# Two experts of a pair in blocks of six pieces instead of two, and a scatter matrix of zeros and ones

### Which function is being tuned?

```python
def swiglu(h, wg, wu, wd):
    return (jax.nn.silu(h @ wg) * (h @ wu)) @ wd

def moe_ffn(h, router, wg, wu, wd):          # D_MODEL 1024, 8 experts, D_FF_EXPERT 3584, float32
    logits = jnp.einsum('bld,de->ble', h, router).astype(jnp.float32)
    top_v, top_i = lax.top_k(logits, TOP_K)  # TOP_K 2
    w = jax.nn.softmax(top_v, axis=-1)
    comb = jnp.sum(jax.nn.one_hot(top_i, N_EXPERTS, dtype=jnp.float32) * w[..., None], axis=-2)
    y = jnp.zeros_like(h)
    for e in range(N_EXPERTS):
        y = y + comb[..., e:e + 1] * swiglu(h, wg[e], wu[e], wd[e])
    return y
```

### What does the change do?

A unit becomes one block of all big pieces and one block of all small pieces: 4 and 4 pieces in the first block, then 6 and 6, and 2 and 2 at the end. Loads, splits and products follow that order. The transposed pick matrix becomes a matrix of zeros and ones, and the weight of a slot, summed along its row by the copy on ScalarE, scales the rows of y where they are split; the scatter of a big job then needs two products per tile instead of three. The diff, with the declarations and the renamed waits left out:

```diff
-            put_lo = sb("put_lo", [P, 2 * P], F32R, scope=moe)
+            put_w = sb("put_w", [P, 2 * P], scope=moe)
+            slot_w = sb("slot_w", [P, 1], scope=moe)
...
+        def place_of(p):
+
+            n = (p + 2) // 6
+            first, size = (6 * n - 2, 6) if n else (0, 4)
+            return first, 2 if n == UNITS else size
+
         def big_at(b, p):
 
-            return PAIR * b + 4 * (p // 2) + p % 2
+            first, size = place_of(p)
+            return PAIR * b + first + p
 
         def small_at(t, p):
 
-            return PAIR * t + 4 * (p // 2) + 2 + p % 2
+            first, size = place_of(p)
+            return PAIR * t + first + size + p
...
             def pair_loads(t, big_e, small_e):
-                for k in range(0, JOB, 2):
-                    for p in (k, k + 1):
-                        expert_piece(big_at(t, p), big_e, p)
-                    for p in (k, k + 1):
-                        expert_piece(small_at(t, p), small_e, p)
+                p = 0
+                while p < JOB:
+                    size = place_of(p)[1]
+                    for k in range(p, p + size):
+                        expert_piece(big_at(t, k), big_e, k)
+                    for k in range(p, p + size):
+                        expert_piece(small_at(t, k), small_e, k)
+                    p += size
...
             def put_part(b):
                 act.wait_ge(put_psum, b + 1)
-                act.activation(put_hi[:, :], OB[:, 0:2 * P], ACT.Copy).then_inc(put_hi_done, 1)
+                act.activation(put_w[:, :], OB[:, 0:2 * P], ACT.Copy, accum_out=slot_w[:, 0:1]).then_inc(slot_w_done, 1)
...
             def y_part(b):
 
                 act.wait_ge(half_used, b * HJOB + HJOB)
-                act.activation(y_hi[:, 0:512], TP[1][:, :], ACT.Copy)
-                act.activation(y_hi[:, 512:1024], TP[2][:, :], ACT.Copy).then_inc(y_hi_done, 1)
+                act.wait_ge(slot_w_done, b + 1)
+                act.activation(y_hi[:, 0:512], TP[1][:, :], ACT.Copy, scale=slot_w[:, 0:1])
+                act.activation(y_hi[:, 512:1024], TP[2][:, :], ACT.Copy, scale=slot_w[:, 0:1]).then_inc(y_hi_done, 1)
...
                     used(2)
                     if n:
                         hT_part(b, n - 1)
+                        used(2)
 
                     act.wait_ge(half_used, b * HJOB + 2 * (6 * n if n else 2))
                     act.wait_ge(hm_done, b * UNITS + (n + 1))
                     act.activation(sg[:, :], PJ[0][:, :], ACT.Silu).then_inc(silu_done, 1)
-                    used()
+                    if n:
+                        used(2)
+                    if n == 1:
+                        put_part(b)
+                        act.activation(puts, OB[:, 256:512], ACT.Copy).then_inc(puts_done, 1)
+                    if n == UNITS - 1:
+                        hT_part(b, n)
                     if n:
                         hs_part(n - 1)
-                    used()
 
                     act.wait_ge(piece_used, t * JOB + (6 * n if n else 2))
                     if t or n:
                         act.wait_ge(small_hm, t * UNITS + n)
                     act.activation(sgs, SB[0][:, 0:256], ACT.Silu).then_inc(small_silu, 1)
-                    if n == 1:
-                        put_part(b)
-                        act.activation(puts, OB[:, 256:512], ACT.Copy).then_inc(puts_done, 1)
-                    used(4)
-                    if n:
-                        used(4 if n < UNITS - 1 else 2)
-
-                act.wait_ge(half_used, b * HJOB + (HJOB - 4))
-                hT_part(b, UNITS - 1)
-                act.wait_ge(piece_used, t * JOB + (JOB - 2))
+                    used(6 if n < UNITS - 1 else 4)
+
                 hs_part(UNITS - 1)
                 if t < SMALLS - 1:
...
-                dve.wait_ge(put_hi_done, b + 1)
-                dve.tensor_tensor(put_lo[:, :], OB[:, 0:2 * P], put_hi[:, :].bitcast(F32), ALU.subtract)\
-                    .then_inc(put_lo_done, 1)
+                dve.wait_ge(slot_w_done, b + 1)
+                dve.tensor_scalar(put_hi[:, :], put_w[:, :], 0.0, None, ALU.is_gt).then_inc(put_done, 1)
...
-                dve.tensor_tensor(y_lo[:, 0:512], TP[1][:, :], y_hi[:, 0:512].bitcast(F32), ALU.subtract)
-                dve.tensor_tensor(y_lo[:, 512:1024], TP[2][:, :], y_hi[:, 512:1024].bitcast(F32),
-                                  ALU.subtract).then_inc(y_lo_done, 1)
+                dve.scalar_tensor_tensor(y_lo[:, 0:512], TP[1][:, :], slot_w[:, 0:1], y_hi[:, 0:512].bitcast(F32),
+                                         ALU.mult, ALU.subtract)
+                dve.scalar_tensor_tensor(y_lo[:, 512:1024], TP[2][:, :], slot_w[:, 0:1], y_hi[:, 512:1024].bitcast(F32),
+                                         ALU.mult, ALU.subtract).then_inc(y_lo_done, 1)
...
-                    used(2)
+                    used(3)
                     if n:
                         hT_part(b, n - 1)
+                        used(4)
                     elif t:
-                        add_scatter(b - 1, 0, TP[1])
-                        add_scatter(b - 1, 1, TP[2])
-                    used(2)
+                        for r in range(4):
+                            add_scatter(b - 1, r, TP[1 + r % 2])
                     if t == 0 and 1 <= n <= 3:
                         over_table(n)
+                    if n == 1:
+                        put_part(b)
                     if n == 4 and t < SMALLS - 1:
                         next_picks(b)
-                    used(2)
-                    if n == 1:
-                        put_part(b)
-                    if n == 0 and t:
-                        add_scatter(b - 1, 2, TP[1])
-                        add_scatter(b - 1, 3, TP[2])
-                    used(2)
+
                     dve.wait_ge(silu_done, b * UNITS + (n + 2))
                     dve.wait_ge(half_used, b * HJOB + 2 * (6 * n + 2 if n else 4))
                     dve.tensor_tensor(hb[:, :], PJ[1][:, :], sg[:, :], ALU.mult).then_inc(hm_done, 1)
-                    if n:
+                    if n == UNITS - 1:
+                        hT_part(b, n)
+                        used(4)
+                    elif n:
+                        used(5)
+                    else:
+                        if t:
+                            add_small(t - 1, 0)
                         used(2)
-                    elif t:
-                        add_small(t - 1, 0)
+                        if t:
+                            add_small(t - 1, 1)
+                        used(3)
                     dve.wait_ge(small_silu, t * UNITS + (n + 1))
                     dve.wait_ge(piece_used, t * JOB + (6 * n + 2 if n else 4))
                     dve.tensor_tensor(hbs, SB[1][:, 0:256], sgs, ALU.mult).then_inc(small_hm, 1)
-                    if n:
-                        used(2 if n < UNITS - 1 else 1)
-                    elif t:
-                        add_small(t - 1, 1)
-                hT_part(b, UNITS - 1)
+                used(1)
                 if t < SMALLS - 1:
                     xg_part(b + 1, True)
-                used(3)
+                used(2)
...
-                    ins = mm3(out[:, 256 * i:256 * i + 256], y_hi[:, c:c + P], y_lo[:, c:c + P], put_hi[:, :],
-                              put_lo[:, :], last or i == 0, last)
+                    pe.matmul(out[:, 256 * i:256 * i + 256], y_hi[:, c:c + P], put_hi[:, :], start=last or i == 0,
+                              stop=False)
+                    ins = pe.matmul(out[:, 256 * i:256 * i + 256], y_lo[:, c:c + P], put_hi[:, :], start=False, stop=last)
...
-                def small_turn(n):
+                def small_turn(n, turned):
                     pe.wait_ge(small_hm, t * UNITS + (n + 1))
-                    pe.wait_ge(hT_lo_done, b * UNITS + (n + 2))
+                    pe.wait_ge(hT_lo_done, b * UNITS + (turned + 2))
+                    if n == UNITS - 1:
+                        pe.wait_ge(small_hT, t * UNITS + n)
...
+                    last = n == UNITS - 1
                     pe.wait_ge(silu_done, b * UNITS + (n + 1))
                     up_half(b, q, PJ[0][:, :], 0)
                     if n:
...
                         scatter(b - 1, 0, TP[1])
                         scatter(b - 1, 1, TP[2])
                     up_half(b, q + 2, PJ[0][:, :], 1)
-                    if t or n:
-                        pe.wait_ge(small_silu, t * UNITS + n)
-                    small_up(SB[0], q // 2, 0)
-                    if n:
-                        small_turn(n - 1)
-                    small_up(SB[0], q // 2 + 1, 1)
-                    if n == 0 and t:
-                        scatter(b - 1, 2, TP[1])
-                        scatter(b - 1, 3, TP[2])
                     if n == 1:
                         if t:
                             pe.wait_ge(ys_done, t)
                         put_transpose(True)
                     pe.wait_ge(hm_done, b * UNITS + (n + 1))
```

(44 more changed lines are left out.)

### What does the profiler show before the change?

The page is one execution under the profiler, slowest core; times in us unless marked ns, Lnnn a source line. Parts: engine busy times, 40 slices in busy tenths (PEclk is TensorE's granted clock), DMA queues, the critical chain, the costliest instruction groups (busy, mean ns, idle before and its releaser), DMA issues.

```text
span 1538.5 us, 24599 instructions
## 1 busy us (share of the span) xinstructions
PE 1501.1 (98%) x9648; PEld 1172.6 (76%) x9648; DVE 931.8 (61%) x1519; ACT 747.7 (49%) x1149; POOL 1.6 (0%) x10
## 2 busy tenths in 40 slices
PE   8999999999999999979999999999999999999995
PEld 7978899999998789956666676666666666766663
DVE  5778676666456777555665565555655655655553
ACT  6347655444443565444444444454445444544442
POOL 0000000000000000000000000000000000000000
PEclk9999999999999999989999999999999999999998
DMA  8353344545543531099999999999999999999991
GB/s 338 106 205 100 131 146 170 181 159 177 184 137 110 192 110 56 1 403 421 420 420 421 419 408 409 422 420 420 422 396 421 420 422 419 393 417 420 420 421 57
DMA packets 62753, 450.60 MB, mean 293 GB/s; under 512 B 6960, under 2 KB 7088, under 8 KB 8624
## 3 DMA queue, kind: packets, MB, share of 16 engines
q1 hardware_dynamic: 62208, 447.84, 73.1%
q10 hardware_dynamic: 432, 1.23, 0.2%
HBM read 447.99 MB, written 1.05 MB: 292 GB/s over the span
## 4 chain that ended last, share of the span: by engine, by line
PE 94%; DVE 3%; DMA 2%; issue 1%; ACT 0%; DVEq 0%; SPq 0%
PE pj L1562 18%; PE pj L1564 17%; PE pj L1563 17%; PE s L2000 13%; PE ob L2021 7%; PE tp L1562 4%; PE tp L1564 4%; PE tp L1563 4%; DMA raw<-m_u 2%; PE ob L1571 1%; PE ob L1667 1%; PE s L1630 1%; PE tp L1937 1%; PE tp L2009 1%; PE tp L1731 1%
## 5 line engine op out<-in xcount | busy, mean ns | idle before, releaser
L1405 DVE TENSOR_TENSOR w_lo<-raw,w_hi 128x1024 fp32r<-128x1024 f32 x336 | 405.1, 1221 | 325.1 <-ACT w_hi L556 323.2
L556 ACT ACTIVATE w_hi<-raw 128x1024 fp32r<-128x1024 f32 x336 | 347.1, 1058 | 347.5 <-PE pj L1564 89.1
L1562 PE MATMUL pj<-x_hi,w_hi 128*128 128x272 f32 (+1 forms) x1120 | 329.1, 294 | 2.6 <-DVE x_lo L1018 1.2
L1564 PE MATMUL pj<-x_hi,w_lo 128*128 128x272 f32 (+1 forms) x1120 | 320.3, 286 | 0.0
L1563 PE MATMUL pj<-x_lo,w_hi 128*128 128x272 f32 (+1 forms) x1120 | 319.9, 286 | 0.0
L546 ACT ACTIVATE w_hi<-raw 128x1024 fp32r<-128x1024 f32 (+1 forms) x180 | 187.0, 1042 | 147.8 <-PE pj L1564 147.8
L909 DVE TENSOR_TENSOR w_lo<-raw,w_hi 128x1024 fp32r<-128x1024 f32 (+1 forms) x180 | 217.0, 1207 | 39.1 <-ACT w_hi L546 38.1
L1562 PEld LDWEIGHTS pj<-x_hi,w_hi 128*128 128x128 f32 x1120 | 210.3, 188 | 7.3 <-DVE w_lo L909 2.2
L1563 PEld LDWEIGHTS pj<-x_lo,w_hi 128*128 128x128 f32 x1120 | 210.9, 188 | 0.8
L2000 PE MATMUL s<-raw,outb 128*64 128x256 f32 x1792 | 211.0, 384 | 0.0
L1564 PEld LDWEIGHTS pj<-x_hi,w_lo 128*128 128x128 f32 x1120 | 210.9, 188 | 0.0
(11 more groups left out here) (319 smaller groups left out, 1562.5 us busy)
## 6 DMA issues: line engine op xcount, KB each, us to landing
raw<-m_g SPq DMA_DIRECT2D x112, 1024.0 KB, 11.2
raw<-m_u SPq DMA_DIRECT2D x112, 1024.0 KB, 11.9
raw<-m_d SPq DMA_DIRECT2D x112, 1024.0 KB, 11.9
raw<-w_in SPq DMA_DIRECT2D x40, 1024.0 KB, 4.9
raw<-f_g SPq DMA_DIRECT2D x11, 1024.0 KB, 4.9
raw<-f_u SPq DMA_DIRECT2D x11, 1024.0 KB, 4.8
raw<-w_out SPq DMA_DIRECT2D x8, 1024.0 KB, 4.9
raw<-f_d SPq DMA_DIRECT2D x8, 1024.0 KB, 4.9
```

Source lines behind the costliest of these rows:

```text
L556: act.activation(ring(w_hi, i, 4, 256), expert_half(at, i % 2), ACT.Copy).then_inc(hi_done, 1)
L1405: dve.tensor_tensor(ring(w_lo, i, 4, 256), src, ring(w_hi, i, 4, 256).bitcast(F32), ALU.subtract).then_inc(lo_done, 1)
L1562: pe.matmul(out, l_hi, r_hi, start=first, stop=False)
L1564: return pe.matmul(out, l_lo, r_hi, start=False, stop=last)
```

### What were the times without the change?

| what | before |
|---|---|
| median of three runs | 1540.2 us (1539.59 to 1540.28) |
| the profiled execution, its time and its span | 1540.35 us, 1538.5 us |
| TensorE busy, share of the span | 1501.1 us, 98% |
| VectorE, ScalarE busy | 931.8 us, 747.7 us |
| loads of expert weights | 336 of 1 MB, 11.2 to 11.9 us from issue to landing |
| window 1400 to 1450 us | TensorE busy 50.00 us, clock 1.00, 420 GB/s |
| window 1300 to 1350 us | TensorE busy 50.00 us, clock 1.00, 400 GB/s |
| waits of the load queue for small products, from 700 us on | 438.8 us and 206.7 us |

### Faster or slower?

About level: a run takes 0.43% less time than it did.

The kernel after takes 1532.84 us (median of five runs, 1532.36 to 1534.37) against 1540.2 us before: 7.4 us less, ratio 0.9957, interval 0.9945 to 0.9968. The forecast was 1525.5 us. The profiled execution took 1534.25 us, with a span of 1532.4 us.

The account below looks back on a forecast made before the run. TensorE narrowly bounds the kernel before, 212.5 against 209.4 us per pair; alone it would gain 23 us, but the stream's end near 1495 us leaves 14 to 15: 1525.5 us, range 1519 to 1534.

Parts of the forecast that it names:

- TensorE was the narrow limit before: Expert stage of the kernel before: a pair costs TensorE 212.5 us against 209.4 us for the weight stream.
- A unit loses 0.7 us by fewer switches between big and small work: Each unit: three round trips between big and small work become one, 0.7 us less, 20 us over 28 units.
- The stream takes over and caps the gain: Weight stream ends at about 1495 us with instruction fetches, so of TensorE's 23 us only 14 to 15 show.
- DVE now splits the last four halves ahead of the small product: VectorE's order of work: the last four halves are split before the small product, perhaps a few tenths per pair.
- The scatter's two products instead of three: Scatter: 32 products of about 0.12 us fewer, 4 us for TensorE; the last scatter gives 1 us at the end.
- The rival, a ring that runs dry behind six small pieces: Load queue runs dry over a microsecond per unit during the 17 us big block; about 1550 us; chance of slower 0.06.

### Why was the prediction right in its direction and wrong in its size?

**The main cause of what was measured.** The kernel got 7.4 us faster (1540.2 to 1532.84) because TensorE, its limit, lost work until the weight stream became the limit inside a pair; and it got no faster than that because the new order put a short VectorE operation behind the last four weight splits of every pair, and TensorE's next work behind that operation. With this one operation moved ahead of the splits, the kernel took 1526.94 us: 5.9 us of the missing 7.3 (5.6 if each kernel is taken against the kernel before that ran beside it). Between the two profiled spans, 1538.5 and 1532.4 us, the gain is made of a stream that ended 3.7 us earlier (1502.6 and 1498.9), 1.3 us less from there to the end of the small job (at 1516.3 and 1511.35), and 1.1 us less behind it, where the last scatter has eight products fewer.

**TensorE was the narrow limit before: right.** The prediction put 212.5 us per pair for TensorE against 209.4 for the stream (84 x 2.49 is 209.2). With a third of the big jobs' products left out the kernel before fell from 1539.9 to 1529.66 us. With the same work left out, an estimated 157 us of TensorE's time, the kernel after went only from 1532.84 to 1530.5.

**A unit loses 0.7 us by fewer switches between big and small work: right.** 29.13 us became 28.44 us in the trace. The switch shows as a first product of 0.43 us against 0.23 to 0.24 for the following ones, now once per unit and not three times. The small products use the array as two tiles of 64 columns (128\*64 in the rows), the big ones whole. That the big products work on fp32r and the small ones on fp32 is not what costs it: four fp32 transposes on the whole array, in the middle of the big products, take 0.44 us, and the big product behind them 0.24. By the Trainium skill, TensorEngine Tiling (Array Packing), Key Properties, a change of the tiling mode drains TensorE; the trace agrees, with about 0.2 us at each switch from small to big work. The other way, 16 small products behind other work take 1.88 us and 48 take 5.33: 0.155 us for the switch.

**The stream takes over and caps the gain: right.** The prediction summed 23 us for TensorE alone and forecast 14 to 15. With the operation moved the stream ends at 1495.5 us, where 1495 was forecast, and the small job of the last pair at 1504.16, where 1503 was forecast. The 1495 is in part luck: 655 + 336 x 2.49 is 1491.6 and not the 1493 stated, and no run takes apart what fills the rest.

**The step that failed: "DVE now splits the last four halves ahead of the small product, which may cost a few tenths per pair".** The operation was seen and mis-sized. It was priced at a few tenths of a microsecond, about its own length on VectorE, where it ends a chain across three engines: last pieces from memory, four splits (4.84 us), the small hidden product (0.42 us), TensorE's small transpose, and, only because TensorE runs in order, the gather and the big down product, which needed none of it. TensorE stood for 12.6 us in four such waits, 6.3, 0.9 and 3.3 us ahead of the three changes of pair and 2.0 us at the end. The cost had two parts. One came back later: TensorE went into the changes of pair late and freed slots of the ring late, and the stream was held up (400 and 389 GB/s from 900 to 940 us, against 422 and 418 with the operation moved; 413 and 404 from 1320 to 1360 us, against 420 and 420; not at the second change, where the wait was 0.9 us), so that it ended at 1498.9 instead of 1495.5 us. The other stood at the end: from the end of the stream to the end of the small job 12.4 us (1498.9 to 1511.35), where the forecast allowed 8 and the kernel with the operation moved took 8.7 (1495.5 to 1504.16). There the down product began after the last split and not after the first, which is 2.5 us of the 3.7, and ran slower, which is the other 1.3 (below). The two parts, 3.4 and 3.7 us, are the 7.1 us between the two profiled spans (1532.4 and 1525.3); between the medians it is 5.9, as the profiled execution of the kernel after lay 1.4 us above its median.

**And the clock, which the forecast left out.** Behind the last wait the granted clock was 0.66 from 1500 to 1505 us, after TensorE had been busy for 3.16 of the 5 us before; from 1501.47 us on products came 0.43 us apart, the level of 1.2 GHz, instead of 0.23, that of 2.4 GHz. The 24 products of the down step took 7.14 us (1500.63 to 1507.77) instead of 5.85 (1494.73 to 1500.58) with the operation moved, where the clock stayed at 1.00. By the Trainium skill, TensorE: Matmul & The Clock Gate, Part 1, the array's clock is gated by its recent activity between these two levels; the trace agrees.

**The scatter's two products instead of three: its work right, its place not seen.** The prediction put 4 us on it for TensorE and 1 us in the final time. With the blocks kept and the scatter as before the kernel took 1536.52 us, 3.7 us more than 1532.84, with ten runs from 1534.01 to 1538.45. Three of the four scatters run at the changes of pair, where TensorE, late by its waits, can hold up the stream (381 and 378 GB/s from 900 to 940 us in that kernel, 400 and 389 in the kernel after), and that stream ended 2.4 us later. So more of the scatter showed than its last eight products; that all of it did is not shown. In the order by twos the same edit alone gave 2.5 us (1537.43 against 1539.92). The blocks alone give 3.4 us over the kernel before and the scatter alone 2.5, together 5.9 of the 7.4; with a spread of 4.4 us in the runs of the first, the difference isn't resolved.

**The rival, a ring that runs dry behind six small pieces: did not happen.** Inside the pairs, away from the changes, the stream of the kernel after moved 419 to 424 GB/s in every window of 20 us that was read.

### What carries over to other kernels?

When loads, splits and products are re-ordered into larger blocks, follow each short operation that sits between two engines and ask what now stands ahead of it in its engine's program: an operation of 0.42 us behind splits that wait for memory cost 5.9 us, because TensorE's own order put independent work behind it. Move such an operation to the earliest place where its inputs are ready. And where two resources are nearly level, work taken from one pays only until the other takes over. A wait ahead of a change of stage then costs a part of its length, since slack and the buffer take up the rest: here three such waits of 10.5 us together moved the end of the stream by 3.4 us. Behind the last piece of the stream nothing takes it up, and a wait of 2.0 us came to cost 3.7, with the late start and the slower clock behind it.

### What was not expected of the hardware?

A third of the big products left out of the kernel with the operation moved changed nothing (1526.94 to 1526.72 us). Not even the 1.9 us of the last down product showed, which stands behind the big pieces of the stream: with less to do TensorE idled (busy 1.05 of 5 us from 1490 to 1495 us), the granted clock fell to 0.53 in the next 5 us, and the 16 products of that step ended at 1500.61 us, the 24 of the full kernel at 1500.58.

Away from the changes of pair the weight stream kept to 419 to 424 GB/s in every window of 20 us that was read of the kernel after. By the Trainium skill, DMA: Bandwidth & Descriptors, Where 436 GB/s comes from, sixteen ports to the on-chip memory give a ceiling of 435 GB/s. The trace agrees in so far as no window of 20 us lies above it, and the stream's 421 GB/s lies 3% below; what sets the 421 no run here shows.
